# Norm weight rows loaded once and spread by TensorE, and a new order of steps where the expert stage begins

### What is the reference?

```python
x = x + parallel_mixer(rms_norm(x, norm_mix_w), ...)   # ends in  mixed @ w_out
hf = rms_norm(x, norm_ffn_w)                           # D_MODEL = 1024
x = x + peer_ffn(hf, w_query, sub_keys, expert_u, expert_v)
return rms_norm(x, norm_final_w)

def retrieve(xb):                                      # inside peer_ffn, 128 tokens
    qry = (xb @ w_query).reshape(t, 8, 2, 128)
    s = einsum('thzk,hznk->thzn', qry, sub_keys)       # 128 keys for each head and half
    ...                                                # top 16 sums of each head -> idx, top_s
    gate = softmax(top_s)
    u, v = expert_u[idx], expert_v[idx]                # 16384 experts, rows of 1024
    act = gelu(einsum('td,thkd->thk', xb, u)) * gate
    return einsum('thk,thkd->td', act, v)
```

### What does the change do?

The sample's copy of the ffn norm weights in all 128 partitions goes, and so does the load of the final norm weights into 128 partitions. Each is loaded as one row of 4 KB into a partition of `xo["p"]` that no longer holds anything needed, and TensorE spreads it by a matmul with a row of ones; the ffn row is used from PSUM, the final row is copied to SBUF by ScalarE. For the queries the ffn weights are applied by dimension, after the transpose, as a scale for each partition (`fcol`, 8 weights in each of 128 partitions). The output weight block 1 takes the slot of the dropped copy and is loaded earlier. On TensorE, ScalarE and VectorE steps at the start of the sample's expert stage change places.

```diff
@@ the ring of PSUM banks
-    (("ps", 7, 0), "V"), (("ps", 7, 1), "V"),
+    (("fr", 0), "V"), (("fr", 1), "V"), (("ps", 7, 0), "V"), (("ps", 7, 1), "V"),
@@ SyncE: helpers
             def last_weight():
-                sp.wait_ge(p_scored, 3)
-                load(wrow[:], rows_bcast(norm_final, D), last_in)
+                load(xo["p"][LAST_ROW], rows_bcast(norm_final, D, 1), last_in)
+            def ffn_column():
+                sp.dma_start(fcol[:], bass.AP(tensor=norm_ffn.tensor, offset=norm_ffn.offset, ap=[[1, P], [P, KD]]),
+                             allow_slow_non_contiguous=True).then_inc(ffn_in["s"], 16)
+            def ffn_row():
+                sp.wait_ge(x_squared, 1)
+                sp.wait_ge(h_ready, 2)
+                load(xo["p"][FFN_ROW], rows_bcast(norm_ffn, D, 1), ffn_in["s"])
             def sample_query(b):
-                if b >= 2:
+                if b == 15:
+                    sp.wait_ge(p_scored, 3)
+                elif b >= 2:
                     sp.wait_ge(scored, NU)
@@ SyncE: order of the loads
             load(ms[:], mask_s, mask_s_in)
+            ffn_column()
             w_use(8)
...
             gate(38)
-            sample_load(wrow_ffn["s"][:], rows_bcast(norm_ffn, D), ffn_in["s"])
+            ffn_row()
+            last_weight()
+            sample_out(1)
             sample_out(6)
...
             bias_table(8)
-            sample_out(1)
             sample_query(0)
...
             sample_query(9)
-            last_weight()
             sample_query(15)
@@ TensorE
+            def spread_row(to, row, half):
+                for at in range(0, P, P // 2):
+                    mm = pe.matmul(to[at:at + P // 2], one_row[row], xo["p"][row, half * 512:(half + 1) * 512], start=True, stop=True)
+                return mm
             def turn_h(half):
-                pe.wait_ge(h_ready, 2 + half + 1)
+                pe.wait_ge(x_added, 2 + half + 1)
...
-                    mm = pe.transpose(to[:, k * CH_S:(k + 1) * CH_S], junk[:, 0, at * P:(at + 1) * P], idm)
+                    mm = pe.transpose(to[:, k * CH_S:(k + 1) * CH_S], xo["s"][:, at * P:(at + 1) * P], idm)
...
             spread_prompt(5)
             spread_prompt(6)
-            spread_prompt(7)
+            spread_ffn(0)
+            spread_ffn(1)
             query(2)
             query(3)
             peer_score(NP + 1)
+            spread_prompt(7)
             for n in range(NP, NU):
                 for j in range(TOPK):
                     spread_pick(pick(n, j))
+                    if n == NP + 1 and j == 7:
+                        spread_last()
@@ ScalarE
             def turned_out(half):
...
-                act.activation(hT_s[:, half * HALF_K:(half + 1) * HALF_K], t_bank(name).rearrange("p (k t) -> p k t", k=HALF_K),
-                               ACT.Copy).then_inc(t_taken, 1)
+                act.wait_ge(ffn_in["s"], 32)
+                for k in range(HALF_K):
+                    at = half * HALF_K + k
+                    ins = act.activation(hT_s[:, at], t_bank(name)[:, k * CH_S:(k + 1) * CH_S], ACT.Copy, scale=fcol[:, at:at + 1])
+                ins.then_inc(t_taken, 1)
...
             scores_out(NP)
+            exps(NP)
             query_out(2)
             query_out(3)
             scores_out(NP + 1)
-            exps(NP)
...
+                    if n == NP + 1 and done == 1:
+                        last_row_out()
@@ VectorE
+            def h_weigh(half):
+                name = ("fr", half)
+                cols = slice(half * 512, (half + 1) * 512)
+                dve.wait_ge(t_done, T_AT[name] + 1)
+                dve.scalar_tensor_tensor(hf["s"][:, cols], xo["s"][:, cols], ssq_ffn[:, 1:2], t_bank(name), ALU.mult, ALU.mult
+                                         ).then_inc(x_taken, 1)
...
             prompt_add(5, 1)
+            second_half(NP)
+            gates(NP)
             prompt_add(6, 0)
             prompt_add(6, 1)
-            second_half(NP)
+            h_weigh(0)
+            h_weigh(1)
             prompt_add(7, 0)
-            gates(NP)
             prompt_add(7, 1)
+            LATER = [{0: first_half, 1: second_half, 3: gates}, {1: first_half, 2: second_half, 3: gates}]
             for n in range(NP, NU):
                 for g in range(len(PARTS[n])):
                     dot(n, g)
                     done = whole(n, g)
                     if n + 1 < NU:
-                        {0: first_half, 1: second_half, 3: gates}.get(done, lambda n: None)(n + 1)
+                        LATER[n == NP].get(done, lambda n: None)(n + 1)
```

More of the change, by code:

```diff
@@ L209 @@
     "ssq_half": 60096, "idx_late": 60032, "late_f": 59968, "first_lo0": 82208, "first_lo1": 71168,
-    "first_hi0": 121312, "first_hi1": 101504, "consts": 190016, "ones": 177184, "ncol": 185184, "taps": 187328,
+    "first_hi0": 121312, "first_hi1": 101504, "consts": 190016, "ones": 177184, "one_row": 221248, "ncol": 185184, "taps": 187328,
     "cbias": 129888, "xraw": 50752, "sq": 138688, "sq_sum": 187712, "h0_hi": 19712, "h0_lo": 37248, "h1_hi": 86976,
@@ L227 @@
     "total": 130176, "inv": 221088, "mixS": 160416, "mixP": 187648, "part_p": 45440, "stream0": 16768,
-    "stream1": 50688, "wo0": 168608, "wo1": 148064, "wo2": 41344, "wo3": 108672, "wo4": 125824, "wo5": 207040,
-    "wo6": 29056, "wo7": 156320, "ffn_p": 223200, "ffn_s": 211136, "wrow": 87168, "xo_p": 215456, "xo_s": 196352,
+    "stream1": 50688, "wo0": 168608, "wo1": 211136, "wo2": 41344, "wo3": 108672, "wo4": 125824, "wo5": 207040,
+    "wo6": 29056, "wo7": 156320, "ffn_p": 223200, "fcol": 130048, "wrow": 87168, "xo_p": 215456, "xo_s": 196352,
     "hf_p": 190528, "hf_s": 125792, "hT_s": 62976, "hT_p": 44416, "junk": 41344, "junk_p": 37248, "wq0": 152192,
@@ L272, in encoder_layer @@
         idm = cm[:, C_IDENT]
-        ones = sb("ones", [P, P])
+        ones, one_row = sb("ones", [P, P]), sb("one_row", [P, P // 2])
         ncol, taps, cbias = sb("ncol", [P, KD]), sb("taps", [P, CORES * CONV_TAPS]), sb("cbias", [P, CORES])
@@ L313, in encoder_layer @@
         stream, wo, wrow = [sb(f"stream{i}", [P, STREAM, D]) for i in range(SRING // STREAM)], [sb(f"wo{k}", [P, D]) for k in range(KD)], sb("wrow", [P, D])
-        wrow_ffn = {kind: sb(f"ffn_{kind}", [P, D]) for kind in KINDS}
+        wrow_ffn, fcol = sb("ffn_p", [P, D]), sb("fcol", [P, KD])
         xo, hf = ({kind: sb(f"{name}_{kind}", [P, D]) for kind in KINDS} for name in ("xo", "hf"))
+        FFN_ROW, LAST_ROW = slice(32, 33), slice(64, 65)
         hT_s, hT_p = sb("hT_s", [P, KD, CH_S]), sb("hT_p", [P, KD, CH_P])
@@ L603, in _ @@
             w_use(22)
-            prompt_load(wrow_ffn["p"][:], rows_bcast(norm_ffn, D), ffn_in["p"])
+            prompt_load(wrow_ffn[:], rows_bcast(norm_ffn, D), ffn_in["p"])
             w_use(23)
@@ L780, in clear_rest @@
                 fill(xp[2][:], 0.0)
+                fill(one_row[:], 1.0)
             fill(ones[:], 1.0)
@@ L1304, in project_out, with spread_ffn, spread_last @@
                         mm.then_inc(projected, 1)
+            def spread_row(to, row, half):
+                for at in range(0, P, P // 2):
+                    mm = pe.matmul(to[at:at + P // 2], one_row[row], xo["p"][row, half * 512:(half + 1) * 512], start=True, stop=True)
+                return mm
+            def spread_ffn(half):
+                to = t_open(("fr", half))
+                pe.wait_ge(filled, 5)
+                pe.wait_ge(ffn_in["s"], 32)
+                t_close(spread_row(to, FFN_ROW, half))
+            def spread_last():
+                pe.wait_ge(last_in, 16)
+                for half in range(2):
+                    mm = spread_row(tr[:, half], LAST_ROW, half)
+                mm.then_inc(last_in, 1)
             def turn_h(half):
                 to = t_open(("hs", half))
-                pe.wait_ge(h_ready, 2 + half + 1)
+                pe.wait_ge(x_added, 2 + half + 1)
                 for k in range(HALF_K):
                     at = half * HALF_K + k
-                    mm = pe.transpose(to[:, k * CH_S:(k + 1) * CH_S], junk[:, 0, at * P:(at + 1) * P], idm)
+                    mm = pe.transpose(to[:, k * CH_S:(k + 1) * CH_S], xo["s"][:, at * P:(at + 1) * P], idm)
                 t_close(mm)
@@ L1356, in prompt_sum @@
             def prompt_sum():
+                pe.wait_ge(last_in, 18)
                 for half in range(2):
@@ L1895, in weights, with last_row_out @@
                     act.activation(diag[:, p % RING], idm, ACT.Copy, scale=a[:, n, j:j + 1]).then_inc(diag_ready, 1)
+            def last_row_out():
+                act.wait_ge(last_in, 17)
+                act.activation(wrow[:], y_out, ACT.Copy).then_inc(last_in, 1)
             def last_norm(kind):
@@ L2548, in dot @@
                     dve.wait_ge(hf_ready, 2)
-                    dve.wait_ge(t_taken, t_count(("hs", 1)))
                 for j in PARTS[n][g]:
@@ L2560, in x_add @@
                 q = 2 - KINDS.index(kind)
```

(21 more changed lines are left out.)

### Where does the old version spend its time?

One profiled execution on the slowest core, in us unless ns is written; L12 is line 12 of the kernel. 1 busy time (PEld: TensorE's weight loads), 2 busy tenths in 40 slices (PEclk: granted clock), 3 DMA queues, 4 the chain that ended last, 5 costly groups with the idle time before them and its releaser, 6 DMA issues.

```text
span 828.9 us, 9422 instructions; the slowest of 8 cores (807.0 to 828.9 us)
## 1 busy us (share of the span) xinstructions
PE 672.1 (81%) x2874; PEld 442.8 (53%) x2874; DVE 499.8 (60%) x1463; ACT 295.8 (36%) x698; POOL 272.3 (33%) x232
## 2 busy tenths in 40 slices
PE   5999999999989799989277839767687686777676
PEld 5997999976778776645033414333243342433232
DVE  5699573247889689442557455573655647456333
ACT  7566753305452155341033122323222222313214
POOL 4034150000224355521504333333343333354332
PEclk9788888889999899989778878989899888987899
DMA  8443617467867899999989999999999999999995
GB/s 262 127 167 101 196 55 251 147 235 246 265 204 249 251 325 296 286 299 319 307 294 304 327 313 332 337 321 330 335 330 332 344 338 331 339 339 327 335 339 209
DMA packets 48449, 228.82 MB, mean 276 GB/s; under 512 B 6384, under 2 KB 9712, under 8 KB 32144
## 3 DMA queue, kind: packets, MB, share of 16 engines
q0 software_dynamic: 27936, 167.78, 61.5%
q1 hardware_dynamic: 20464, 60.45, 22.4%
HBM read 227.56 MB, written 0.66 MB: 275 GB/s over the span
## 4 chain that ended last, share of the span: by engine, by line
PE 44%; DMA 23%; issue 12%; DVE 10%; ACT 6%; POOL 4%; SPq 0%; DVEq 0%; POOLq 0%; ACTq 0%
DMA rows<-in_experts,idx 17%; PE acc L901 15%; PE tr L1349 11%; DMA urows<-in_experts,idx_p 3%; POOL rows L759 3%; DVE junk L2554 3%; PE acc L1323 2%; PE sc L901 2%; PE acc L906 2%; DMA vrows<-in_experts,idx_p 2%; PE tr L1282 2%; ACT a L1889 1%; DVE xcb L2256 1%; PE tr L1070 1%; ACT diag L1895 1%
## 5 line engine op out<-in xcount | busy, mean ns | idle before, releaser
L1349 PE MATMUL tr<-rows,diag 128*128 128x512 f32 x512 | 265.9, 679 | 100.0 <-ACT diag L1895 98.1
L2554 DVE SCALAR_TENSOR_TENSOR junk<-rows,hf_s 128x1024 f32<-128x1024 f32 x128 | 155.2, 1225 | 157.8 <-DMA rows<-in_experts,idx 156.9
L1349 PEld LDWEIGHTS tr<-rows,diag 128*128 128x128 f32 x512 | 108.7, 218 | 246.8 <-issue 133.2
L759 POOL DMA_INDIRECT rows<-in_experts,idx x126 | 153.6, 1219 | 251.0 <-PE tr L1349 188.4
L901 PE MATMUL acc<-h_hi,w_hi 128*128 128x462 f32 (+1 forms) x272 | 109.1, 401 | 12.5 <-DVE h_lo L2190 8.0
L901 PE MATMUL acc<-h_lo,w_hi 128*128 128x462 f32 (+1 forms) x272 | 104.0, 382 | 0.0
L901 PE MATMUL acc<-h_hi,w_lo 128*128 128x462 f32 (+1 forms) x256 | 97.5, 381 | 0.0
L738 POOL DMA_INDIRECT urows<-in_experts,idx_p x32 | 37.4, 1167 | 151.3 <-DVE idx_p L2453 92.5
L901 PEld LDWEIGHTS acc<-h_hi,w_hi 128*128 128x128 f32 x272 | 55.3, 203 | 23.7 <-DVE h_lo L2190 8.4
L901 PEld LDWEIGHTS acc<-h_lo,w_hi 128*128 128x128 f32 x272 | 55.7, 205 | 3.0
L901 PEld LDWEIGHTS acc<-h_hi,w_lo 128*128 128x128 f32 x256 | 51.8, 202 | 3.5
(11 more groups left out here) (342 smaller groups left out, 909.2 us busy)
## 6 DMA issues: line engine op xcount, KB each, us to landing
wraw<-in_w_in SPq DMA_DIRECT2D x40, 512.0 KB, 11.9
stream<-in_w_query SPq DMA_DIRECT2D x16, 512.0 KB, 7.5
wq<-in_w_query SPq DMA_DIRECT2D x16, 512.0 KB, 25.6
wo_p<-in_w_out SPq DMA_DIRECT2D x8, 512.0 KB, 6.4
wo<-in_w_out SPq DMA_DIRECT2D x8, 512.0 KB, 10.0
xraw<-in_xT SPq DMA_DIRECT2D x8, 462.0 KB, 5.5
bias<-in_bias_s SPq DMA_DIRECT2D x8, 288.0 KB, 6.5
rows<-in_experts,idx POOLq DMA_INDIRECT x126, 10.6
```

Of the source, the lines that this page charges most:

```text
L759: pool.indirect_dma_start(out=rows[p % RING][:], out_offset=None, in_=experts, in_offset=bass.IndirectOffsetOnAxis(ap=idx[:, n, j:j + 1], ...
L1349: mm = pe.matmul(st_y[:, h * 512:(h + 1) * 512], diag[:, p % RING], rows[p % RING][:, D + h * 512:D + (h + 1) * 512], start=False, stop=(p ...
L2554: own.add(dve.scalar_tensor_tensor(junk[:, p % 2], rows[p % RING][:, 0:D], 1.0, hf["s"][:], ALU.mult, ALU.mult, accum_out=dots[:, n, j:j + ...
```

### How fast was the old version?

| what | value |
|---|---|
| time, median of 3 runs | 827.88 us (822.06 to 833.69) |
| the profiled execution's own time | 830.74 us |
| its span, slowest core (others) | 828.9 us (807.0 to 823.8) |
| TensorE busy | 672.1 us (81%) |
| VectorE, ScalarE, GpSimd busy | 60%, 36%, 33% |
| DMA | 228.82 MB, mean 276 GB/s; 48449 packets, 6384 under 512 B |
| gathers, share of 16 engines' span | 61.5% |
| other loads, share | 22.4% |
| chain that ended last | PE 44%, DMA 23%, issue 12%, DVE 10% |

### Did it help?

Change in run time: -0.64%.

The changed kernel takes 820.24 us (median of 20 runs), the kernel before 830.89 us in the 20 runs beside it. In some executions of either kernel the four cores of a die show a lower granted clock and take longer, so every ratio here compares undisturbed executions alone, and every mean over cores takes in only dies whose four clocks are above 0.86. The ratio is 0.9936, 95% interval 0.9908 to 0.9963. Of the 827.88 us of before that is 5.3 us less, or 822.6 us; 823 us was predicted.

The account below looks back on a forecast made before the run. The prediction took the kernel to be bound by its DMA engines from about 395 us on. Bytes 3.1 us plus idle time 3.1 us minus added work 1.2 us gave 5 us less: 823 us, range 815 to 830 us.

Parts of the forecast that it names:

- The expert stage is bound by its DMA engines: From about 395 us to the end: DMA share 0.98 in most windows, TensorE and VectorE mostly waiting for expert tiles.
- Two dropped copies, 1.6 us each by their bytes: Norm-row loads of 512 KB at 477 us and near 330 us become 4 KB rows: 3.1 us less together.
- Idle time of 3.1 us closed by the new order: At 427 to 441 us: first dot product about 6.5 us earlier, enough to close 3.1 us of DMA idle time.
- Added work of about 1 us (1.2 us in the sum): Short matmuls, one copy, scaled copies per half and 1,024 early 4-byte packets: perhaps 1 us net, 1.2 in the sum.
- the rival: Early 4-byte packets delay the second stage's input; TensorE stalls some 9 us, kernel takes 832 us; no separate chance given.

### Why was the prediction right in its number and wrong in parts of its working?

The change makes the kernel 5.3 us faster (ratio 0.9936, 0.9908 to 0.9963); 5 us was forecast. The forecast added up 3.1 us for two dropped copies of 512 KB and 3.1 us of DMA idle time closed by the new order of steps, and took off 1.2 us of added work. The main cause, in the mean of the cores, is the changed loads and not the order: with the loads alone changed and the old order kept, the cores finished 4.5 us earlier (give or take 1.6); with the order alone changed, 0.8 us earlier (give or take 1.6), both on one chip. The forecast had it the other way round, 3.1 - 1.2 = 1.9 us for the loads and 3.1 us for the order, and the two errors nearly cancelled: that the total came out is luck.

- **The expert stage is bound by its DMA engines: right.** Eight more plain loads of 512 KB in that stage cost 13.8 us (give or take 4.0), 1.7 us each, against the 1.6 us that their bytes take at 333 GB/s. That TensorE mostly waits there was said too strongly: it is busy 241.74 of 320 us.
- **Two dropped copies, 1.6 us each by their bytes: wrong for the early one, not settled for the late one.** The early copy, at about 330 us, was priced like the late one because the queue was full there. But a full queue was not a bound stage. Halving all eight output weight blocks ahead of the expert stage, 2.1 MB, moved the cores by only 2.1 us (give or take 1.4) instead of 6.3, and TensorE is busy nearly all of that stretch (65.38 of 71 us on one core). With the early copy dropped and nothing gained from its freed slot, the cores finished 1.3 us later than before (give or take 2.0), the added work included. For the late copy, the final norm row, eight loads of its spread form cost 3.1 us each, so it could have been worth more than its bytes. Changed alone it measured 0.4 us more (give or take 2.5); on top of the ffn part it measured 2.6 us less (give or take 2.7).
- **What the freed slot brought: left out of the sum, and it carries the load changes' clearest part.** The prediction gave output weight block 1, which moved into the slot of the dropped copy and is loaded earlier, no term. Its 512 KB no longer follow the last bias table. With the ffn part alone changed, the block's place was worth 3.1 us (give or take 2.2). In the ten kernels with whole blocks, the stretch from that bias table to the residual sum takes 41.4 to 42.2 us with the block early and 43.9 to 46.1 us with it late. About half of this is a wait of TensorE for a gather of the prompt, 2.7 to 9.6 us long, which stands there on 14 of 48 cores with the block late and on 1 of 32 with it early. The Trainium skill, DMA: Bandwidth & Descriptors, on issuing engines not being separate DMA queues, says that transfers started by different engines run on the same 16 DMA engines and interleave. The trace agrees: with a SyncE load behind the table, one gather of GpSimd kept TensorE waiting for 6.4 us, and with that load moved ahead the same core has no such wait.
- **Idle time of 3.1 us closed by the new order: the step that failed.** Its first half held: the first dot product came 5.0 us behind the last prompt stage instead of 11.5 us, and from the residual sum to the ninth gather the cores took 37.7 us with the order alone against 44.0 us. But the end did not move. The 3.1 us were read from one core. In the mean of eight cores, 40 to 60 us after the residual sum, 2.2 us were lost with the old order and 0.7 us with the new one. But 60 to 100 us after it the new order lost 1.3 us and the old one 0.3 us, and over the whole 100 us they lost 4.4 and 4.3 us: most of what closed in one place opened in another. On the slowest cores it shows as a DMA share of 0.36 in 434 to 441 us after the change and of 0.21 in 436 to 443 us with the order alone. In the first of these the picks 5 to 8 are weighed as one group after the last of their gathers, so the slots of the ring come free late and the next request waits until 435.79 us.
- **Added work of about 1 us (1.2 us in the sum): right in size.** From the residual sum to the first gather request all cores take 15.1 to 15.2 us instead of 14.2 to 14.4; four scaled copies of ScalarE for each half take 1.14 us where one copy took 0.60 us. The packets of 4 bytes cost nothing that shows: TensorE was busy 84.21 of the first 100 us, 84.33 before on the same core. So the rival fell in which they stall TensorE for some 9 us; no row had given that figure.

Open is how the 4.5 us of the loads divide between the block's new place and the late copy (0 to 3 us). Open is also the slowest core, which the metric follows. With the loads alone its ratio is 0.9974 (0.9931 to 1.0017), which doesn't show a gain by itself, with the order alone 1.0016 (0.9972 to 1.0060). With the ffn part changed and the final row as before, the new order has 0.9945 (0.9906 to 0.9983) and the old one 1.0016 (0.9973 to 1.0060), though the cores' means are alike, 2.1 us earlier (give or take 2.8) and 1.9 us (give or take 2.2). So the order may help the slowest core once the loads are changed.

### What carries over to other kernels?

In this kernel bytes had their full price only where waits on transfers set the end. So ask for each load which transfer with a waiting consumer it shares the engines with, and try moving it ahead of that one, rather than only count its bytes. Read an idle gap on all cores before pricing it, and over a stretch long enough to see whether it opens again elsewhere; here closing it brought next to nothing. In the stage bound by DMA, a row spread to 128 partitions by the DMA engines was a dear load, 3.1 us against 1.7 us for the same bytes. And measure the parts even where the total came out: here two errors hid each other.

### What did the runs show of the hardware?

A spread load, 128 partitions reading the same 4 KB, costs about 3.1 us in a saturated stage, a plain load of the same 512 KB in packets of the same number 1.7 us; with eight of each in flight among gathers the core moved 286 to 310 GB/s against 320 to 337 GB/s at the same DMA share of 0.96 to 1.00. Why is open.

Spreading both ffn halves by TensorE from a row with one partition took 1.93 us at a granted clock of 1.00:

```profile
389.46 1.93 PE L1321 MATMUL tr<-xo_p,one_row 1*64 1x512 f32 x8
```
